# Multiplications by the identity into an unread PSUM bank, ahead of ten waits of TensorE, in a two-block transformer kernel on one core

**Profile.** The page is one execution under the profiler, slowest core; times in us unless marked ns, Lnnn a source line. Parts: engine busy times, 40 slices in busy tenths (PEclk is TensorE's granted clock), DMA queues, the critical chain, the costliest instruction groups (busy, mean ns, idle before and its releaser), DMA issues.

```text
span 2538.6 us, 29790 instructions
## 1 busy us (share of the span) xinstructions
PE 2383.9 (94%) x11221; PEld 1966.1 (77%) x11221; DVE 1789.2 (70%) x1680; ACT 1464.9 (58%) x1562; POOL 56.7 (2%) x99
## 2 busy tenths in 40 slices
PE   7888999887999999999999999997889999889997
PEld 5677788676788888888888888886777887777886
DVE  5675554675889898989898988887765455554454
ACT  4522444363777777777777777775574446455444
POOL 0000000002200000000000000000010000000000
PEclk9999999998999999999999999998999999999999
DMA  7203554404999999999999999995403545413542
GB/s 294 104 5 117 183 193 165 172 34 153 363 333 388 326 384 331 377 337 379 335 378 336 372 342 377 340 372 198 141 4 133 199 168 180 144 68 133 197 157 78
DMA packets 264116, 589.69 MB, mean 232 GB/s; under 512 B 8417, under 2 KB 39377, under 8 KB 263760
## 3 DMA queue, kind: packets, MB, share of 16 engines
q1 hardware_dynamic: 261376, 579.38, 62.7%
q0 software_dynamic: 2608, 8.93, 1.1%
q10 hardware_dynamic: 32, 0.02, 0.0%
HBM read 587.22 MB, written 1.05 MB: 232 GB/s over the span
## 4 chain that ended last, share of the span: by engine, by line
PE 80%; DVE 9%; ACT 6%; DMA 3%; issue 2%; ACTq 0%; DVEq 0%; SPq 0%
PE up L1914 15%; PE up L1916 15%; PE up L1915 15%; PE acc L1914 8%; PE acc L1916 8%; PE acc L1915 8%; DVE wl L1296 4%; ACT wh L764 3%; PE up L2368 2%; DMA raw<-in_ffn_w 2%; PE acc L2235 1%; PE up L2131 1%; PE tp L2271 1%; PE acc L2117 1%; DMA raw<-in_hg_w_in 1%
## 5 line engine op out<-in xcount | busy, mean ns | idle before, releaser
L1603 DVE TENSOR_TENSOR wl<-raw,wh 128x2048 fp32r<-128x2048 f32 x378 | 864.8, 2291 | 127.2 <-ACT wh L984 124.3
L984 ACT ACTIVATE wh<-raw 128x2048 fp32r<-128x2048 f32 x378 | 727.1, 1924 | 226.9 <-PE up L1916 136.8
L1914 PE MATMUL up<-wh,xTh 128*128 128x512 f32 x1888 | 760.0, 403 | 45.3 <-DVE wl L1296 6.5
L1916 PE MATMUL up<-wh,xTl 128*128 128x512 f32 x1888 | 744.7, 394 | 0.0
L1915 PE MATMUL up<-wl,xTh 128*128 128x512 f32 x1888 | 743.9, 394 | 0.0
L1296 DVE TENSOR_TENSOR wl<-raw,wh 128x2048 fp32r<-128x2048 f32 x171 | 389.6, 2291 | 383.4 <-ACT wh L764 382.1
L764 ACT ACTIVATE wh<-raw 128x2048 fp32r<-128x2048 f32 x171 | 325.0, 1917 | 378.6 <-PE up L1916 208.7
L1914 PEld LDWEIGHTS up<-wh,xTh 128*128 128x128 f32 x1888 | 360.0, 191 | 128.0 <-issue 35.8
L1916 PEld LDWEIGHTS up<-wh,xTl 128*128 128x128 f32 x1888 | 359.3, 190 | 77.4
L1915 PEld LDWEIGHTS up<-wl,xTh 128*128 128x128 f32 x1888 | 360.6, 191 | 71.5 <-issue 0.7
L1914 PE MATMUL acc<-wh,hTh 128*128 128x512 f32 x848 | 330.7, 390 | 2.3 <-DVE hTl L1623 1.5
(11 more groups left out here) (360 smaller groups left out, 1950.6 us busy)
## 6 DMA issues: line engine op xcount, KB each, us to landing
raw<-in_moe_w_gate SPq DMA_DIRECT2D x126, 1024.0 KB, 6.3
raw<-in_moe_w_up SPq DMA_DIRECT2D x126, 1024.0 KB, 6.8
raw<-in_moe_w_down SPq DMA_DIRECT2D x126, 1024.0 KB, 5.8
raw<-in_ffn_w SPq DMA_DIRECT2D x32, 2048.0 KB, 8.6
raw<-in_hg_w_in SPq DMA_DIRECT2D x7, 2048.0 KB, 13.2
raw<-in_da_w_in SPq DMA_DIRECT2D x6, 2048.0 KB, 8.4
raw<-in_ffn_w_gate SPq DMA_DIRECT2D x11, 1024.0 KB, 6.9
raw<-in_ffn_w_up SPq DMA_DIRECT2D x11, 1024.0 KB, 11.0
```

The costliest lines, as they stand in the source:

```text
L984: f(wh[:, x % SPLITS, :], raw[:, x % RAW, :], ACT.Copy).then_inc(moe["hi"], 1)
L1603: V.tensor_tensor(wl[:, x % SPLITS, :], raw[:, x % RAW, :], wh[:, x % SPLITS, :].bitcast(F32), ALU.subtract).then_inc(moe["lo"], 1)
L1914: mm(out, x_hi, w_hi, start=start, stop=False)
L1916: return mm(out, x_lo, w_hi, start=False, stop=stop)
```

**Old kernel.**

| | before |
|---|---|
| time, median of 3 runs | 2544.25 us (2544.16 to 2549.97) |
| the profiled execution's own time / its span | 2540.45 us / 2538.6 us |
| TensorE matmul (PE) busy | 2383.9 us (94%), 11221 instructions |
| TensorE weight load (PEld) busy | 1966.1 us (77%) |
| VectorE (DVE) busy | 1789.2 us (70%) |
| ScalarE (ACT) busy | 1464.9 us (58%) |
| chain that ended last | PE 80%, DVE 9%, ACT 6%, DMA 3%, issue 2% |
| mean granted TensorE clock | 0.977 of full speed |

**Computes.**

```python
def first_block(x, ...):
    h = x
    for layer in range(2):
        y = hgrn2_mixer(h, ...) if layer == 0 else diff_attention_mixer(h, ...)
        h = layer_norm(ALPHA * h + y, ln_g[layer, 0], ln_b[layer, 0])
        y = swiglu(h, ...) if layer == 0 else moe_swiglu(h, ...)   # 8 experts, top 2
        h = layer_norm(ALPHA * h + y, ln_g[layer, 1], ln_b[layer, 1])
    return h

def second_block(x, p, ...):
    h = x
    for i in range(2):
        hn = rmsnorm(h, mix_norm[i])
        if i == 0:
            h = h + conformer_conv(hn, ...)       # product, gate, 31 taps, layernorm, silu, product
        else:
            k, v, c = shared_kv(h, ...)           # c: running sum of log forget gates
            h = h + fox_attention(hn, w_q, w_o, k, v, c)
        hn = rmsnorm(h, ffn_norm[i])
        h = h + square(relu(hn @ ffn_w1[i])) @ ffn_w2[i]
        gate = sigmoid(rmsnorm(h, ple_norm[i]) @ ple_w_gate[i])
        h = h + gate * (p[i] @ ple_w_proj[i])
    return rmsnorm(h, final_norm)
```

**Change tried.** A new helper multiplies the 128x128 identity by itself a number of times into a bank that nobody reads then. It is called ten times: nine times ahead of a wait, and once (the start) behind the first transposes and ahead of the first weights. In the two calls of `turn_rows` that have `between`, it runs between the transposes of block 0 and the wait for block 1. At the end of the mixture of experts two waits change places.

```diff
+        def keep_busy(bank, n):
+            for _ in range(n):
+                mm(bank[:, 0:P], ident, ident, start=True, stop=True)

-        def turn_rows(t0, src, ready):
+        def turn_rows(t0, src, ready, between=None):
             for b in range(NB):
                 turn_block(t0, src, b, ready)
+                if b == 0 and between is not None:
+                    keep_busy(*between)
...
         turn_rows(T_x, h, lambda b: pe.wait_ge(s_x[b], 16))
+        keep_busy(acc[:, 3, :], 10)
         project(g_hg, t_hg, 8, T_x, 4)
...
         def enter_da(b, part):
             if b == 0:
+                if part == 0:
+                    keep_busy(tp[:, 0, :], 7)
                 turn_block(T_da, h, part, normed(N_LN1))
...
-        turn_rows(T_moe, h, normed(N_LN2))
+        turn_rows(T_moe, h, normed(N_LN2), (up[:, 1, :], 14))
...
         ins.then_inc(s_turned_in, 1)
+        keep_busy(up[:, 1, :], 6)
         pe.wait_ge(s_ra, 1)
...
         start = counter(0, 0)
+        keep_busy(acc[:, 3, :], 5)
         pe.wait_ge(s_vecs, 2)
         gather(start)
...
         expert(final, counter(n_extra, LAST - 1), None)
+        pe.wait_ge(moe["added"], final(4, 4))
+        keep_busy(acc[:, 3, :], 7)
         pe.wait_ge(moe["yel"], final(1, 1))
-        pe.wait_ge(moe["added"], final(4, 4))
         for b in range(NB):
             give_back(final, b, give_banks[2 * b:2 * b + 2])
...
         def enter_cv(b, part):
             if part == 0:
+                if b == 0:
+                    keep_busy(tp[:, 0, :], 15)
                 turn_ready(T_cv, H_CV, BLOCK[b])
...
-        turn_rows(T_cn, ctm, normed(N_CB))
+        turn_rows(T_cn, ctm, normed(N_CB), (up[:, 0, :], 14))
...
+                keep_busy(acc[:, 3, :], 6)
                 turn_rows(d["T_q2"], h, lambda b: None)
...
                 pe.wait_ge(s_Te, d["T_o"])
+                keep_busy(acc[:, 3, :], 14)
                 pe.wait_ge(s_kb, 32)
                 pe.wait_ge(s_qz, 6)
```

**Predicted.** TensorE was taken to bound the kernel, idling at waits and then running at a lower clock. Missing clock of 11.7 us plus an estimated 5 us made 17 us; about half, 9 us, gave 2535 us, range 2525 to 2543 us.

**After the run.** The edit hardly moved the run time (-0.2%).

| | before | after |
|---|---|---|
| time, median of 18 runs each | 2546.94 us (2541.15 to 2551.88) | 2540.9 us (2538.06 to 2545.45) |
| ratio after / before | | 0.998 (95% interval 0.9972 to 0.9987) |
| the profiled execution's own time / span | 2540.45 / 2538.6 us | 2544.99 / 2543.1 us |
| mean granted TensorE clock | 0.977 | 0.981 |
| TensorE matmul instructions, busy | 11221, 2383.9 us | 11417, 2402.8 us |

The change makes the kernel 0.2% faster: 5.1 us of 2546.94, by the interval 3.3 to 7.1 us. The two spans therefore say nothing, and the traces are read by stages.

The account below looks back on a forecast made before the run.

Parts of the forecast that it names:

- the clock is what the waits cost: In five stretches around waits, missing clock times TensorE's busy time sums to 11.7 us that full clock would save.
- every place gives back half: Over all places with added multiplications, about half of 17 us, 9 us, is gained; the clock still falls in some waits.
- The smaller places: The start and the two attentions: an estimated 5 us more of missing clock, added to the 11.7 us.
- the added multiplications stay off the path: Fifteen take 1.7 to 2.7 us inside a 4.7 us wait; almost nothing of all 98, 11 to 18 us, reaches the path.
- The size of one multiplication: One added multiplication is as large as 32 of 128 columns: 0.11 us at the high clock, 0.18 us in the slow stretch.
- The rival named: The clock falls anyway; added multiplications outlast shorter waits by half to one microsecond each, about 2550 us; no separate chance given.

**Why the prediction was right in its direction and wrong in its size.**

The prediction said 9 us faster; the kernel became 0.2% faster, 5.1 us (3.3 to 7.1). The main cause of the outcome is the router. With the three groups of multiplications around the router alone, the kernel ran at a ratio of 0.9973 (0.9961 to 0.9985), 6.9 us faster; with the other seven groups alone it ran at 1.0011 (1.0000 to 1.0021), no faster. The two together make the change: 0.9973 x 1.0011 = 0.9984, for a measured 0.998. That the total still came to over half of the 9 us is luck: a gain larger than forecast at the router and losses where gains were forecast partly cancel.

**That the clock is what the waits cost: right at the router.** The prediction took the missing clock times the busy time as what could be saved. Its sum had two of the four stretches of 13 us around the router, 4.5 us, and half of that as the gain. The other two, in the trace before:

```profile
624.00:637.00 13.00, 12.03 (x60) 10.18 (x60) 7.99 (x5) 10.05 (x8) 11.00 (x26) 0.94 0.46 153
637.00:650.00 13.00, 9.85 (x39) 7.73 (x38) 8.34 (x5) 6.00 (x4) 11.23 (x23) 0.87 0.92 337
```

All four give 0.23 x 6.58 + 0.37 x 8.06 + 0.06 x 12.03 + 0.13 x 9.85 = 6.5 us. The stage from the first attention's last output to the second expert's gather took 160.5 us before and 153.7 to 153.8 us in four of the five traces with the router's multiplications: 6.7 us less, all of it. In these four traces the clock was 1.00 in all four stretches; with the router's groups alone the routing product took 2.98 us for 4.47 us and the first gather 3.82 us for 5.80 us. The fifth, that of the changed kernel itself, took 158.7 us; there the clock stood at 0.88 and 0.76 in two of the stretches. So these multiplications do not get their gain in every execution. The Trainium skill, "TensorE: Matmul & The Clock Gate", section "What's actually happening", says that "the default state is throttled, and activity releases the throttle"; the trace agrees, with 1.00 in place of 0.63 from 611 to 624 us when only unread multiplications were added.

**That every place gives back half: wrong.** This was the term of the sum that decided. The router gave all, 6.7 us where half of the counted 4.5 us was forecast; the other places gave nearly nothing. At the experts' end the prediction's rule (missing clock times busy time) held 4.6 us in two stretches, 0.38 x 5.29 + 0.27 x 9.72. Added multiplications did lift the first of them from 0.62 to 0.99, but the stage of 1150.3 us became only 0.3 to 0.6 us shorter. The products there ran sooner, and so did the normalization on VectorE that waits for them, so that the first product behind it began 1.4 us sooner (below, before and after; the second expert's gather began at the same time in both). But TensorE still idled for 2.3 and 1.9 us around the normalization, the clock fell again, 0.75 in the stretch behind for 0.73 before, and by the end of the stage 0.6 us of the 1.4 were left.

```profile
1757.85 0.77 PE L1914 MATMUL up<-wh,xTh 128*128 128x512 f32 x1 [1.70 <-DVE xTl L1325]
...
1756.45 0.77 PE L1921 MATMUL up<-wh,xTh 128*128 128x512 f32 x1 [1.89 <-DVE xTl L1325]
```

Behind the convolution it was much the same, as the changed kernel's timeline of TensorE shows:

```profile
1885.21 3.29 PE L1901 MATMUL up<-cst 128*128 128x128 f32 x28
1890.44 0.63 PE L1895 MATMUL tp<-cst,arena 128*128 128x128 f32 x4 [1.94 <-DVE xTl L1310]
1892.40 1.11 PE L1895 MATMUL tp<-cst,arena 128*128 128x128 f32 x4 [1.34 <-DVE xTl L1310]
1893.17 0.77 PE L1921 MATMUL acc<-wh,xTh 128*128 128x512 f32 x1
1893.74 0.63 PE L1922 MATMUL acc<-wl,xTh 128*128 128x512 f32 x1
```

Of the wait, 5.06 us long before, 3.29 us are filled, two gaps of 1.94 and 1.34 us are left, and the products behind them take 0.63 us, the duration at the low clock, where 0.39 us is that at the high one. That a wait was only partly filled was foreseen; that what remains can undo nearly the whole of it, and not half, was not.

The smaller places, on which the prediction put 5 us more, gave none of it. The second attention lost 3.5 us, as told next. At the entry of the first attention the products behind the added seven still took 0.63 us in the trace after, the low clock's duration, and from the first level product of the HGRN mixer to the last output product of that attention the traces with them took 437.5 to 438.4 us, for 438.4 us in the kernel before. At the start the multiplications lifted the clock of the first products, but in all four traces that have them it then fell to 0.87 from 26 to 39 us, where it was 1.00 in all four without, and the first stage ended 1.8 us later on average (131.9 for 130.1 us).

**That the added multiplications stay off the path: wrong at two places.** The prediction took one wait of 4.7 us and said that "the other places are alike". They are not. Fourteen multiplications ahead of the second attention's scores stand behind the wait that ends last, so that TensorE idles for 5.4 us and only then starts on them. They took 4.86 us on the chain and put the scores off by 4.7 us, and 1.1 us of it came back because the scores then ran at the higher clock, 30.6 us to the attention's last output for 31.7 us: from the gate sums to there 53.4 us for 49.9 us. Alone in the kernel before, they made it slower by a ratio of 1.0012 (1.0002 to 1.0023). Moved one line up, ahead of that wait, they cost nothing, 49.9 us, and gained nothing. The diff alone showed three waits in a row there; only the releaser of the wait in the trace (ScalarE's write of the transposed queries) told which one mattered, and the trace before had it already, 5.4 us. The six in the shared key and value stage ahead also stand wrongly, 1.6 us of work ahead of transposes that were free to go; from there to the gate sums the traces show 19.9 to 21.1 us with them and 19.8 to 20.1 us without, so they gain nothing.

**The size of one multiplication: half of what it is.** The prediction read 0.11 us from a row that counts 32 instructions, and took each for one multiplication. A float32 multiplication in this kernel is two instructions, as 196 new ones for 98 show, and 14 of them took 3.29 us at the high clock, 0.235 us each. The ten groups took 25.8 us in the trace after and not 11 to 18. Inside a wait this did no harm, since the longest group, 3.51 us, lies in a wait that still lasted 2.3 us behind it; in front of the scores the 14 cost their full 4.86 us on the chain. The Trainium skill, "FP8 and Floating Point Precision", section "TensorE Precision Notes", says that true FP32 takes four passes through the array; the trace agrees, since 128 columns of float32 took about as long as the 512 columns of one of the split products, which start 0.23 us apart.

**The rival named, 2550 us through multiplications that outlast short waits, did not come about.** None of those with a wait behind them outlasts it; the largest cost came from a group that had its wait in front of it.

What stays open: whether the start's multiplications, which end their stage 1.8 us later, also cost the whole run that much. Without them the changed kernel ran at a ratio of 0.9984 (0.9975 to 0.9993), not to be told from 0.998. Open too is why one of five traces with the router's multiplications lost most of their gain: the idle gaps there, 1.78 and 1.67 us, were as long as in the others.

**What to carry to other kernels.**

Before putting idle work into a wait, find in the trace what ends that wait, and put the work ahead of that very wait: one line too late it stands on the path with its full length. Look at the whole stage and not at one gap: three gaps close together, each filled, kept the clock up through some 50 us and gave back all that it had cost, while a filled gap with an unfilled one behind it gave little or nothing. Take the price of such work from a row of the same type and shape, and see how many instructions one call makes. Compare stretches by the work in them and not by the same times in two traces, since a gain ahead shifts everything behind it. Time the parts of a change alone when the whole moves by less than two executions of one program differ.

**What the runs showed of the hardware that was not expected.**

The granted clock can fall although no single gap is long. In the trace with the scores' multiplications ahead of their wait, TensorE worked from 2229.15 us for 3.29 us, idled for 2.23 us, and the scores that followed ran at the low clock:

```profile
2230.00:2232.00 2.00, 2.00 (x20) 2.00 (x20) 2.00 (x1) 0.21 (x1) 0.00 (x0) 1.00 0.63 256
2232.00:2234.00 2.00, 0.44 (x4) 0.24 (x3) 0.14 (x1) 1.76 (x3) 0.00 (x0) 1.00 0.02 4
2234.00:2236.00 2.00, 1.33 (x5) 1.33 (x6) 0.07 (x1) 1.89 (x3) 0.00 (x0) 0.64 0.00 0
2236.00:2238.00 2.00, 2.00 (x7) 1.59 (x7) 1.32 (x4) 0.88 (x4) 0.00 (x0) 0.51 0.00 0
```

The clock is at full speed through nearly all of the idle stretch and falls just before the work comes back at 2234.67 us. The length of one gap does not decide: in the kernel before it stayed at 1.00 from 18 to 52 us, with a gap of 2.62 us that ended at 29.93 us and products of 0.40 us behind it, and in the router's stage of the kernel with the router's groups alone gaps of 1.78 and 1.66 us did not bring it down. Where it falls also differs between executions: the same three groups held it at 1.00 in four traces and not in the fifth, with gaps of 1.78 and 1.67 us. The time of an execution goes with its mean granted clock. Of 12 runs of the kernel with the router's groups alone seven had 0.980 or 0.981 and took 2533.15 to 2538.0 us, and five had 0.977 or 0.978 and took 2541.99 to 2545.0 us; of 23 runs of the kernel before on the same chip nine had 0.976 or 0.977 and took 2540.95 to 2545.89 us, and eight had 0.973 or 0.974 and took 2548.55 to 2551.77 us. In which stage the clock was lost in these runs is not shown.
